# Moving six column sums and spreads of normalisation blocks later in TensorE's list

**Profile.** The page is one execution under the profiler, slowest core; times in us unless marked ns, Lnnn a source line. Parts: engine busy times, 40 slices in busy tenths (PEclk is TensorE's granted clock), DMA queues, the critical chain, the costliest instruction groups (busy, mean ns, idle before and its releaser), DMA issues.

```text
span 3192.5 us, 54358 instructions
## 1 busy us (share of the span) xinstructions
PE 3006.4 (94%) x18978; PEld 2905.2 (91%) x18978; DVE 2026.4 (63%) x3685; ACT 982.6 (31%) x2197; POOL 1428.1 (45%) x933
## 2 busy tenths in 40 slices
PE   8999999999999999998989999889899999999887
PEld 7889888888999999998878888889899999999887
DVE  4566888465655565567565588855655655565675
ACT  4234777342000000004442277753300000000252
POOL 4233545464333343345554455545533333343563
PEclk9999999999999999999999999999899999999998
DMA  3497444211111111111103666522011111111111
GB/s 111 178 316 242 123 122 126 98 40 47 40 53 39 46 53 39 46 46 61 40 21 127 187 138 140 130 81 73 28 53 44 42 53 39 46 52 40 48 54 55
DMA packets 163132, 264.63 MB, mean 83 GB/s; under 512 B 95057, under 2 KB 108897, under 8 KB 162641
## 3 DMA queue, kind: packets, MB, share of 16 engines
q1 hardware_dynamic: 163024, 263.21, 26.8%
HBM read 197.74 MB, written 65.42 MB: 82 GB/s over the span
## 4 chain that ended last, share of the span: by engine, by line
PE 78%; DVE 9%; issue 4%; ACT 4%; POOL 3%; DMA 1%; SPq 0%; DVEq 0%; ACTq 0%; POOLq 0%
PE ps L1324 30%; PE ps L1034 12%; PE ps L1035 12%; PE ps L1036 12%; PE ps L1232 4%; PE ps L1208 3%; POOL pre_sums L891 1%; DVE sublayer_out L2058 1%; PE ps L1180 1%; DVE neg_max L2227 1%; DVE out_partial L2252 1%; PE ps L1055 1%; PE ps L1181 1%; PE ps L1069 1%; ACT probs_t_hi L1687 1%
## 5 line engine op out<-in xcount | busy, mean ns | idle before, releaser
L855 POOL TENSOR_TENSOR weight_hi<-weight_raw,ones 128x1024 fp32r<-128x1024 f32 x179 | 354.9, 1982 | 1169.0 <-PE ps L1036 598.8
L2295 DVE TENSOR_TENSOR sublayer_out<-ps,sublayer_out 128x352 f32<-128x352 f32 x1008 | 527.8, 524 | 516.4 <-PE ps L1036 507.9
L1324 PE MATMUL ps<-act_hi,weight_hi 128*128 128x352 f32 x2112 | 686.1, 325 | 10.1 <-ACT ffn_act L1735 4.8
L1324 PE MATMUL ps<-act_hi,weight_lo 128*128 128x352 f32 x2112 | 683.8, 324 | 0.0
L1324 PE MATMUL ps<-act_lo,weight_hi 128*128 128x352 f32 x2112 | 683.7, 324 | 0.0
L869 POOL TENSOR_TENSOR weight_lo<-weight_raw,weight_hi 128x1024 fp32r<-128x1024 f32 x193 | 477.1, 2472 | 54.9 <-ACT weight_hi L1725 28.1
L1034 PE MATMUL ps<-act_hi,weight_hi 128*128 128x352 f32 (+2 forms) x1392 | 469.7, 337 | 29.6 <-DVE weight_lo L2102 11.4
L1035 PE MATMUL ps<-act_lo,weight_hi 128*128 128x352 f32 (+2 forms) x1392 | 457.1, 328 | 0.0
L1036 PE MATMUL ps<-act_hi,weight_lo 128*128 128x352 f32 (+2 forms) x1392 | 456.8, 328 | 0.0
L931 POOL TENSOR_TENSOR probs<-probs,row_inv 128x1024 f32<-128x1024 f32 (+8 forms) x288 | 311.0, 1092 | 322.8 <-DVE row_inv L2235 321.6
L1324 PEld LDWEIGHTS ps<-act_hi,weight_hi 128*128 128x128 f32 x2112 | 399.2, 189 | 14.4 <-issue 6.9
(11 more groups left out here) (177 smaller groups left out, 5763.1 us busy)
## 6 DMA issues: line engine op xcount, KB each, us to landing
weight_raw<-units SPq DMA_DIRECT2D x201, 512.0 KB, 3.3
k_hi<-kB_hi SPq DMA_DIRECT2D x32, 328.0 KB
qA_hi<-stage_hi SPq DMA_DIRECT2D x16, 528.0 KB, 3.4
qA_lo<-stage_lo SPq DMA_DIRECT2D x16, 528.0 KB, 4.5
q_hi<-qA_hi SPq DMA_DIRECT2D x16, 528.0 KB
q_lo<-qA_lo SPq DMA_DIRECT2D x16, 528.0 KB
kA_hi<-stage_hi SPq DMA_DIRECT2D x8, 656.0 KB, 3.0
kA_lo<-stage_lo SPq DMA_DIRECT2D x8, 656.0 KB, 4.7
```

Of the source, the lines that this page charges most:

```text
L855: pool.tensor_tensor(wh[:, slot, :], wraw[:, slot, :], ones[:, 0:1].to_broadcast((P, UW)), ALU.mult).then_inc(w_hi[slot], 1)
L1324: mm = nc.tensor.matmul(ps[:, 3 * slot + b, 0:TB], a, x, start=(k == 0 and pas == 0), stop=(k == KD - 1 and pas == 2))
L2295: V.tensor_tensor(y[:, m, c], src, y[:, m, c], ALU.add).then_inc(f_acc, 1)
```

**Timings so far.**

- three runs: 3195.41, 3198.25, 3200.84 us
- profiled execution: 3194.3 us, span 3192.5 us
- TensorE matmuls busy: 3006.4 us, 94% of the span
- VectorE busy: 2026.4 us, 63%
- GpSimd busy: 1428.1 us, 45%
- ScalarE busy: 982.6 us, 31%
- mean granted TensorE clock: 0.974
- chain that ended last: TensorE 78%, VectorE 9%, ScalarE 4%, GpSimd 3%
- TensorE waited before `cols` (L1055) for VectorE's post_sums: 24.3 us, 8 times
- the same for GpSimd's post_sums: 7.3 us, 2 times
- TensorE waited before `spread` (L1069) for the diagonal: 9.9 us, 7 times

**Computes.**

```python
def rms_norm(x, g):
    xf = x.astype(jnp.float32)
    y = xf * lax.rsqrt(jnp.mean(xf * xf, axis=-1, keepdims=True) + EPS)
    return (y * g.astype(jnp.float32)).astype(x.dtype)
...
            r = r + rms_norm(y, g_mix_post[i])          # y: attention's output projection
            h = rms_norm(r, g_ffn_pre[i])
            f = (jax.nn.silu(h @ w_gate[i]) * (h @ w_up[i])) @ w_down[i]
            r = r + rms_norm(f, g_ffn_post[i])
            e = p[i] @ w_ple[i]
            gate = jax.nn.sigmoid(rms_norm(r, g_ple_gate[i]) @ w_ple_gate[i])
            r = r + rms_norm(e * gate, g_ple_post[i])
```

**Change tried.** For the first block (b - 1 = 0) in the two projections `cols` moves from tile 5 to tile 6 of block 1 and `spread` from tile 6 to tile 7; in the two gate stages `cols` moves from tile 6 to the start of tile 7 and `spread` from its step 2 to its step 6. For the third block of the two feed-forward outputs both move from the gate's first group and the place after the fourth per-layer-embedding group to the places after the second and the sixth such group. No other engine's list changes, and the work is the same.

```diff
@@ -1417,6 +1417,8 @@
                         among = [(5, 4, do(cols, n)), (6, 5, do(spread, n))]
                         if late:
                             among = [(6, 1, do(cols, n)), (7, 2, do(spread, n))]
+                        if b == 1:
+                            among = [(7, 0, do(cols, n)), (7, 6, do(spread, n))] if late else [(6, 4, do(cols, n)), (7, 3, do(spread, n))]
                         for u in LATE:
                             place(name, u, b, among=[x[1:] for x in among if x[0] == u] if b else ())
 
@@ -1436,8 +1438,8 @@
                 pre = [(sf, "pre", b) for b in range(NB)]
                 ple(0, {5: do(spread, (sf, "post", 1))}, 3)
                 pe.wait_ge(f_acc, 24 * NF * (layer + 1))
-                place(gate, 0, 0, key=pre[0], among=[(6, do(cols, (sf, "post", 2)))])
-                ple(1, {3: do(spread, (sf, "post", 2))})
+                place(gate, 0, 0, key=pre[0])
+                ple(1, {1: do(cols, (sf, "post", 2)), 5: do(spread, (sf, "post", 2))})
                 place(gate, 0, 1, key=pre[1])
                 ple(2, {})
                 place(gate, 0, 2, key=pre[2])
```

**Predicted.** TensorE's products fill most of the span, but each touched stage ends in a chain through the spread and VectorE's scaling. 6.5 + 3.8 - 5.0 = 5.3 us more on 3198.25 gave 3203.5 us, 8 in 10 between 3195 and 3208.

**Outcome.** The kernel needs nearly the same time, 0.43% more.

The changed kernel took 3208.82 us (median of 6 runs, 3207.56 to 3212.04) against 3195.56 us for the kernel before (6 runs): 13.3 us more, a ratio of 1.0043 (95% interval 1.003 to 1.0056). So it is slower, and the time lies just above the range that was forecast. The forecast of 5.3 us more was added to 3198.25 us; with the further runs the kernel before stands at 3195.56 us, so the difference is missed by more (8.0 us) than the time (5.3 us).

What follows compares the result with a forecast made beforehand.

Steps and rivals of the forecast that it cites:

- Four later spreads lengthen the chain: After the projections and in the gate stages: VectorE idles for the later spread, so TensorE's next column sum waits longer, 3.24 to about 6.2 us.
- Their price, 10.3 us: Four later spreads: 3.0 to 3.5 us lost per projection, about 6.5 us for two; 1.9 us per gate stage, 3.8 us.
- TensorE's slower restart: In the two projections: TensorE restarts slower behind the longer wait, so each loses 3.0 to 3.5 us, the spread's shift about 3.0.
- Two feed-forward moves gain 5 us: Third block, feed-forward stages: 18 products, 2.9 us, run inside TensorE's 3.58 us wait for GpSimd; evictions hold part back; 2.5 us each.
- The rival of the prediction: Feed-forward moves gain near 6 us each, VectorE slack hides half the delays: about 3191 us; chance of faster 0.14.

**Why the prediction was wrong.**

The main cause of the slower time is the place of four spreads. With the four moves in the projections and gate stages alone the kernel took 12.5 us more than before (ratio 1.0037), and with only their spreads moved and the column sums left in place it took 14.7 us more (ratio 1.0038); the two can't be told apart, and each is as much as the 13.3 us of the whole change within the noise. In the trace TensorE's wait at the next column sum grew by 2.84 and 2.85 us in the two projections and by 1.91 and 1.90 us in the two gate stages, 9.5 us in all.

**Four later spreads lengthen the chain: right.** The spread is the matmul that hands a block's inverse root to VectorE. The prediction said that VectorE stands idle for it and then works almost without a gap up to the add that releases TensorE's next column sum. Measured from the start of the scaling to that column sum, the first projection took 10.41 us before and 10.37 us after, so the whole delay passed through. It said that the wait at that column sum grows from 3.24 to about 6.2 us; it was 6.08 us. With the column sum back at its old place the finished diagonal lay for 6.0 us until TensorE came to the spread, and the loss was the same within the noise. In the kernel before VectorE had already stood idle 1.95 us for this spread, so an earlier place might have gained; no run tried one.

**Their price, 10.3 us (6.5 for the projections, 3.8 for the gate stages): somewhat too small, within what the runs allow.** The four moves alone cost 12.5 us (the interval of the ratio makes 8 to 16 us of it). The shift itself is read well: from the first block's column sum to the second's the first projection took 16.15 us before (663.95 to 680.10) and 15.16 us after (668.24 to 683.40); the first sum itself had moved 3.84 us back, so 19.00 us compare with 16.15, 2.85 us more, where 3.0 was said. For the gate stages 1.9 us each were said. In the last one the spread came 5.02 us behind the column sum before; after, it came 3.53 us behind a column sum that 21 products, 3.36 us, had put back, so 1.87 us later.

Above two shifts of 3.0 us the prediction's 6.5 us leave 0.5 us for TensorE's slower restart behind the longer waits. Here more was measured: with the four moves alone TensorE's busy time for the same products was 3.4 us above that of the kernel before (3009.8 against 3006.4 us). In the first projection the products between the second block's column sum and its spread took 6.63 us before, with a mean granted clock of 0.74 in 680.2 to 686.7 us, and 7.60 us after the whole change, at 0.64. But with the feed-forward moves alone, where the wait ahead of these products was as short as before (3.22 us), they took 8.17 us. At the start of the last gate stage too, behind the same wait of 2.96 us, some 10 products were slow before and 18 after, and with the feed-forward moves alone that stretch was 1.1 us longer than before as well. So slow products are seen, and what part of them is the change's own stays open.

The Trainium skill, "TensorE: Matmul & The Clock Gate", section "Part 1: The HAM clock gate", says that the throttled clock is the default and that activity releases it. The trace agrees in that the slow products counted here, 0.29 us each at a granted clock of 0.50 or 1.2 GHz, stand behind waits, and that the clock is back at 1.00 while TensorE works (3098.6 to 3101.0 us before).

**Two feed-forward moves gain 5 us: the step that failed.** The prediction took the products that now run inside TensorE's 3.58 us wait for GpSimd's sums as saved, less a part that ScalarE's evictions hold back. The wait did shrink, to 0.74 us in the run with these two moves alone. No gain could be measured: that run took 3197.34 us against 3196.04 us (ratio 1.0001, interval 0.9992 to 1.0009). The groups that TensorE made early filled their three banks, and before the fourth it stopped 3.30 us for ScalarE's eviction, which had not been a wait in that place. ScalarE evicts the first group only behind its fourth act_hi (the high part of the next stage's input), and these follow GpSimd's residual adds, which start only when GpSimd's sums end. So the same GpSimd sums held TensorE by another way. The prediction named these evictions but priced them at a fraction, without adding up when the first of them could come: sums' end at 1504.3 us, first eviction at 1509.08 us, 4.7 us later.

With ScalarE's evictions put two activations earlier as well the kernel took 3194.04 us, 3.3 us less than with the two moves alone. In its trace the eviction wait fell to 0.90 us, yet the first stage became only 1.3 us shorter, because the next wait, for GpSimd's sums of the next normalisation, rose from 1.20 to 3.08 us. So the order of ScalarE's list held a part of the gain back, and behind it stood a further wait, whose own cause stays open.

**The rival of the prediction,** a time near 3191 us from feed-forward gains of 6 us each and slack in VectorE, fell on both counts: no gain could be measured, and the delay passed through without slack.

The sum as corrected: 12.5 us from the four moves and 1.3 us from the two, each as measured alone, 13.8 us, against 13.3 us for the whole. The 8.5 us between that and the 5.3 us of the prediction are 6.3 us from the feed-forward term (5 us less, where 1.3 us more was measured) and 2.2 us from the delays, and the 1.3 us is itself within what the measurement can't tell from nothing.

**What to carry to other kernels.**

Before a step is put later in an engine's list to fill a wait, look at who waits for its result: here the consumer was idle for the spread, and a place 12 to 18 products later cost the time of those products at each of four places, since TensorE only met a longer wait at its next column sum, 9.5 us for the four. When a producer runs ahead into a wait, follow the buffers that it fills to the engine that empties them, and write down the earliest moment at which the first is free. Here that moment hung on the same event as the old wait, and nothing was gained; a wait taken away is worth only what the next one in line leaves of it.

**What the runs showed of the hardware that was not expected.**

Behind waits of the same length TensorE's slow level lasted differently long. Stretches of the trace before (us; PE, PEld, DVE, ACT and POOL busy with their instructions; granted clock; DMA share; GB/s):

```profile
1492.50:1495.50 3.00, 2.96 (x18) 2.96 (x19) 3.00 (x3) 3.00 (x8) 3.00 (x3) 1.00 0.99 405
3095.40:3098.40 3.00, 2.98 (x10) 3.00 (x11) 3.00 (x8) 3.00 (x8) 0.62 (x1) 0.50 0.42 147
```

The stretches after that answer to them:

```profile
1496.50:1500.80 4.30, 4.30 (x18) 4.30 (x19) 4.30 (x4) 3.25 (x8) 4.16 (x3) 0.66 0.99 408
3106.70:3112.20 5.50, 5.50 (x19) 5.50 (x20) 3.69 (x9) 3.79 (x9) 0.57 (x1) 0.50 0.28 98
```

At the end of the first feed-forward stage, behind 2.79 us of waiting for evictions each time, the clock stayed at 1.00 before, and 18 products took 3.0 us; after, its mean was 0.66, and 18 products took 4.3 us. At the start of the last gate stage, behind 2.96 us each time, the clock was at 0.50 for 3.0 us before and for 5.5 us after. So a difference of about 1 us in a stage that holds such waits can't be read from one profile of each kernel.
